# Input norm joined with the q/k/v projection, attention interleaved with the convolution, layer norm in the gate stage, down weights gathered as float32

## The diff under test

`stage_front` replaces `stage_a` and `stage_attn_proj`: the input norm of one quarter of the tokens goes on while TensorE projects q, k and v of the quarter before it. `stage_attn_conv` replaces `stage_conv` and `stage_attn_core`: TensorE's program is cut into steps of about eight convolution or projection matmuls, and after each step stands a piece of attention (scores of a head pair, four transposes, or half of the value product). PSUM banks of the projection, of the taps and of the score tiles are one where there were two, or half as large. The convolution's output goes to DRAM as float32; GpSimd adds up its sum and its sum of squares over channel blocks. `stage_gate` replaces `stage_conv_norm` and `stage_c`: two float32 matmuls for each quarter finish the sums, and the output is read back, centred by GpSimd, scaled by VectorE and passed through SiLU by ScalarE, while the first gate products run. Sigmoids become tanh of half the argument, with the factor 0.5 in other constants. The down weights are gathered whole as float32, so 128 casts are left of 160. The gate/up copy is stored and gathered in two halves of the contracted dimension, each with a semaphore of its own.

```diff
-HDN = 2 * D
-N_CASTS = 5 * NE
+HGU = KC * DE
+N_CASTS = 4 * NE
 RING = 5
-CH_CONV, CH_V, CH_K, CH_Q, CH_C, CH_M, N_CH = 0, 16, 17, 18, 26, 74, 82
...
-            self.stage_a(es)
-            self.stage_conv(es)
-            self.stage_conv_norm()
-            self.stage_attn_proj(es)
-            self.stage_attn_core()
+            self.stage_front(es)
+            self.stage_attn_conv()
             self.att_es.close()
-            self.stage_c()
+            self.stage_gate()
         with ExitStack() as es:
...
-            ex, m = divmod(self.n_precast, 5)
+            ex, m = divmod(self.n_precast, 4)
             self.n_precast += 1
-            if m < 4:
-                r0, dst, src = ex * 128 + 32 * m, self.wguB, I['w_gu']
-                pool.dma_start(out=dst[r0:r0 + 32, :].rearrange("a (b c) -> (a b) c", c=2048),
-                               in_=src[r0:r0 + 32, :].rearrange("a (b c) -> (a b) c", c=2048)).then_inc(self.s_wB[ex // 8], 16)
-            else:
-                r0, dst, src = ex * 128, self.wdnB, I['w_dnA']
-                pool.dma_start(out=dst[r0:r0 + 128, :].rearrange("a (b c) -> (a b) c", c=2048),
-                               in_=src[r0:r0 + 128, :].rearrange("a (b c) -> (a b) c", c=2048)).then_inc(self.s_wB[ex // 8], 16)
-
...
+            for tt in range(4):
+                pe_xT(tt)
+            for n in range(4):
+                pe_v(n)
+                if n > 0:
+                    pe_sum(NP * n - 1)
+                for m in range(NP):
+                    pe_qk(n, m)
+                    if m > 0:
+                        pe_sum(NP * n + m - 1)
+                    if m % 2 == 1 and n < 3:
+                        pe_xT(4 * (n + 1) + m // 2)
+            pe_sum(4 * NP - 1)
...
+        psA = self.ps(les, "psA", [128, 512])
+        psB = self.ps(les, "psB", [128, 512])
+        psC = self.ps(les, "psC", [128, 512])
+        psS = self.pss(les, "psSc", 2, [128, 2, 256])
         psT = self.pss(les, "psT", 2, [128, 4, 128])
-        psO = self.ps(les, "psO", [128, 8, 128])
...
+        steps = [(c, n, s) for c in range(9) for n in range(4) for s in range(8) if (c < 8 or s >= 4) and (c > 0 or s < 4)]
...
+        def attn_at(g):
+
+            j, k = divmod(g, 16)
+            out = []
+            if k % 2 == 0 and j < NT:
+                out.append(('score', j, k // 2))
+            if k % 2 == 1:
+                f = (k - 11) // 2 % 8
+                jj = j if k >= 11 else j - 1
+                if 0 <= jj < NT:
+                    out.append(('trans', jj, f))
+            if k in (4, 12) and j > 0:
+                out.append(('pv', j - 1, k // 12))
+            return out
+
...
+        def pe_conv(c, n, s):
+            ns = slice(n * 512, (n + 1) * 512)
+            if s < 4:
+                i = 4 * c + n
+                if s == 0 and i > 0:
+                    pe.wait_ge(u_done, i)
+                if s == 2 and i > 0:
+                    pe.wait_ge(gated, i)
+                w = self.ring_wait(CH_CONV + 2 * c + s // 2) if n == 0 and s % 2 == 0 else self.wr[(CH_CONV + 2 * c + s // 2) % RING]
+                ps = psA if s < 2 else psB
+                for kc in range(8 * (s % 2), 8 * (s % 2) + 8):
+                    m = pe.matmul(ps[:], w[:, kc, :], xnT[:, kc, ns], start=(kc == 0), stop=(kc == KC - 1))
+                if s % 2 == 1:
+                    m.then_inc(proj_a if s < 2 else proj_b, 1)
+                return
+            ch, p = c - 1, s - 4
+            i = 4 * ch + n
+            if n == 0:
+                pe.wait_ge(diag_done, 4 * ch + p + 1)
+                if p == 0:
+                    pe.wait_ge(u_done, 4 * (ch + 1))
+            if p == 0 and i > 0:
+                pe.wait_ge(evicted, i)
+            for k in range(8 * p, min(8 * p + 8, CW)):
+                m = pe.matmul(psC[:], diag[:, k, :], u[ch % 2][:, n * 512 + k:n * 512 + k + 512], start=(k == 0), stop=(k == CW - 1))
+            if p == 3:
+                m.then_inc(taps, 1)
...
+            for g in range(G_END):
+                if g < len(steps):
+                    pe_conv(*steps[g])
+                for kind, j, q in attn_at(g):
+                    if kind == 'score':
+                        pe_score(j, q)
+                    elif kind == 'trans':
+                        pe_trans(j, q)
+                    else:
+                        pe_pv(j, q)
...
+        def act_gate(c, n):
+            i = 4 * c + n
+            act.wait_ge(proj_b, i + 1)
+            if i >= 2:
+                act.wait_ge(u_done, i - 1)
+            act.activation(out=sig[i % 2][:], in_=psB[:], func=AF.Tanh, scale=0.5).then_inc(gated, 1)
+
+        def act_conv(ch, n):
+            i = 4 * ch + n
+            act.wait_ge(taps, i + 1)
+            if i >= NCV:
+                act.wait_ge(summed, 2 * (i - NCV) + 1)
+                act.wait_ge(conv_stored[i % NCV], 16 * (i // NCV))
+            act.activation(out=cv[i % NCV][:], in_=psC[:], func=AF.Identity, bias=self.pc('dwb', ch)).then_inc(evicted, 1)
+            act.wait_ge(evicted, i + 1)
+            if i >= 2:
+                act.wait_ge(summed, 2 * (i - 2) + 2)
+            act.activation(out=sq[i % 2][:], in_=cv[i % NCV][:], func=AF.Square).then_inc(squared, 1)
+
...
+        def dve_u(c, n):
+            i = 4 * c + n
+            dve.wait_ge(gated, i + 1)
+            dve.wait_ge(proj_a, i + 1)
+            if c >= 2 and n == 0:
+                dve.wait_ge(taps, 4 * (c - 1))
+            dve.scalar_tensor_tensor(out=u[c % 2][:, 30 + n * 512:30 + (n + 1) * 512], in0=sig[i % 2][:], scalar=1.0, in1=psA[:],
+                                     op0=ALU.add, op1=ALU.mult).then_inc(u_done, 1)
...
+        def pool_sum(ch, n):
+            i = 4 * ch + n
+            pool.wait_ge(evicted, i + 1)
+            if ch > 0:
+                pool.wait_ge(summed, 2 * (i - 4) + 1)
+            pool.tensor_tensor(out=sums[:, 0, n, :], in0=sums[:, 0, n, :], in1=cv[i % NCV][:], op=ALU.add).then_inc(summed, 1)
+            pool.wait_ge(squared, i + 1)
+            if ch > 0:
+                pool.wait_ge(summed, 2 * (i - 4) + 2)
...
+            for g in range(G_END):
+                if g < len(steps):
+                    c, n, s = steps[g]
+                    if s == 7:
+                        pool_sum(c - 1, n)
+                    if s == 3 and n == 3:
+                        self.ring_to(CH_CONV + 2 * c + RING + 2)
+                    if g % 16 in (1, 6, 11) or g in (45, 93, 141, 189, 237):
+                        self.precast(1)
+                if g > 0 and g % 8 == 0 and g <= 16 * NT:
+                    pool_diag((g - 8) // 16, (g // 8 - 1) % 2)
+            self.ring_to(CH_C + RING)
+
+        def sp_prog():
+            for i in range(32):
+                sp.wait_ge(evicted, i + 1)
+                sp.dma_start(out=self.convS[i // 4, i % 4], in_=cv[i % NCV][:]).then_inc(conv_stored[i % NCV], 16)
 
...
+    def gate_order(self):
+        out = []
+        for j in range(KC):
+            for n in range(4):
+                i = 4 * j + n
+                out += [(i, 0), (i, 1), (i, 3)] + ([(i, 2)] if i > 1 else [(0, 2), (1, 2)] if i == 1 else [])
+        return out
...
+        def pool_centre(n):
+            for c in range(8):
+                k = 8 * n + c
+                if c == 0:
+                    pool.wait_ge(n_mean, 2 * n + 2)
+                pool.wait_ge(cl_loaded[k % NL], 16 * (k // NL + 1))
+                pool.tensor_tensor(out=cl[k % NL][:], in0=cl[k % NL][:], in1=sums[:, 0, n, :], op=ALU.subtract).then_inc(centred, 1)
...
+            for k in range(32):
+                n, c = divmod(k, 8)
+                if k >= NL:
+                    sp.wait_ge(silu_done, k - NL + 1)
+                sp.dma_start(out=cl[k % NL][:], in_=self.convS[c, n]).then_inc(cl_loaded[k % NL], 16)
...
+        def pe_sums(n):
+            if n > 0:
+                pe.wait_ge(n_mean, 2 * n)
+                pe.wait_ge(n_var, n)
+            pe.matmul(psYc[0][:], self.ones_f[:], sums[:, 0, n, :], start=True, stop=True)
+            pe.matmul(psYc[1][:], self.ones_f[:], sums[:, 1, n, :], start=True, stop=True).then_inc(s_sum, 1)
...
+                else:
+                    if j == 0:
+                        pe.wait_ge(silu_done, 8 * (n + 1))
+                    if i == 0:
+                        pe.wait_ge(n_mean, 8)
+                        pe.wait_ge(n_var, 4)
                     for kc in range(8):
-                        m = pe.matmul(psYa[nb][:], wo[:, 8 + kc, :], oT[:, kc, ns], start=(kc == 0), stop=(kc == 7))
-                    m.then_inc(proj, 1)
+                        m = pe.matmul(psYc[nb][:], w[2][:, kc, :], aT[:, kc, ns], start=(kc == 0), stop=(kc == 7))
+                m.then_inc(proj, 1)
+                if i == 0 and kind != 2:
+                    pe_sums((1, 2, None, 3)[kind])
...
+        def act_silu(n):
+            for c in range(8):
+                k = 8 * n + c
+                act.wait_ge(scaled, k + 1)
```

(171 more changed lines are left out.)

864 lines of the change are left out of this document (387 added, 477 removed).

## The program it belongs to

```python
def reference(x, mem, ...):
    xn = rms_norm(h, norm_mix_g[l])
    ca, cb, q, k, v, gl = jnp.split(xn @ w_in[l], splits, axis=-1)
    # conformer_conv: u = ca * sigmoid(cb); causal depthwise convolution, 31 taps, 1024 channels;
    #                 silu(layer_norm(u)) @ w_conv_out
    y_conv = conformer_conv(ca, cb, ...)
    # 16 query heads, 2 key/value heads of 64; RMS norm of q and k; window of 128; relative bias; sinks
    y_attn = sliding_window_gqa(q, k, v, ...) @ w_attn_out[l]
    g = jax.nn.sigmoid(gl.reshape(B, T, N_BRANCHES, D))
    h = h + (g[:, :, 0] * y_conv + g[:, :, 1] * y_attn) @ w_mix_out[l]
    h = h + memory_cross_attention(rms_norm(h, norm_x_g[l]), rms_norm(mem, norm_mem_g[l]), ...)
    # 4 groups of 8 experts, top 2 of one group: sum of gate * (silu(x @ w_g) * (x @ w_u)) @ w_dn
    h = h + hierarchical_moe(rms_norm(h, norm_moe_g[l]), ...)
    return h
```

## Baseline

| | core 4 |
|---|---|
| span | 3638.7 us |
| PE (TensorE matmul) busy | 2802.5 us, 77% |
| DVE (VectorE) busy | 1111.7 us, 31% |
| ACT (ScalarE) busy | 848.0 us, 23% |
| POOL (GpSimd) busy | 635.0 us, 17% |
| mean granted TensorE clock, core 4 | 0.891 |
| spans of the 8 cores | 3569.7 to 3638.7 us |
| DMA packets | 105000, 597.80 MB |

### One profiled run, no edit

The page is one execution under the profiler, slowest core; times in us unless marked ns, Lnnn a source line. Parts: engine busy times, 40 slices in busy tenths (PEclk is TensorE's granted clock), DMA queues, the critical chain, the costliest instruction groups (busy, mean ns, idle before and its releaser), DMA issues.

```text
span 3638.7 us, 42919 instructions; the slowest of 8 cores (3569.7 to 3638.7 us)
## 1 busy us (share of the span) xinstructions
PE 2802.5 (77%) x14602; PEld 1385.6 (38%) x14864; DVE 1111.7 (31%) x1498; ACT 848.0 (23%) x1703; POOL 635.0 (17%) x716
## 2 busy tenths in 40 slices
PE   3999996695557999999968995774478988888840
PEld 2344442342223444444434553442234443444410
DVE  5211103324553111111124553453223322323227
ACT  5000004445553111111104332341011211111100
POOL 0000000002222121111200010001223433333310
PEclk9999998896667999999979997996789999999975
DMA  8999999999999999999996558416897699898999
GB/s 226 110 113 119 116 118 114 112 126 110 110 112 120 127 140 133 122 127 122 127 206 148 130 120 77 87 48 81 216 290 237 216 270 312 239 256 241 271 312 311
DMA packets 105000, 597.80 MB, mean 164 GB/s; under 512 B 31815, under 2 KB 48327, under 8 KB 75600
## 3 DMA queue, kind: packets, MB, share of 16 engines
q0 software_dynamic: 71264, 482.51, 75.6%
q1 hardware_dynamic: 33536, 112.54, 11.5%
HBM read 1023.25 MB, written 251.41 MB: 350 GB/s over the span
## 4 chain that ended last, share of the span: by engine, by line
PE 58%; DMA 23%; DVE 7%; issue 6%; ACT 5%; another core or an unknown queue 1%; DVEq 0%; POOL 0%; SPq 0%; ACTq 0%; POOLq 0%
DMA s_wgu<-wguB,s_widx 11%; PE p_psC L481 6%; PE p_psG L936 6%; PE p_psG L931 6%; PE p_PM L1178 4%; PE p_psGt L1879 4%; PE p_psUp L1879 4%; PE p_psQ L662 3%; ACT s_P L815 3%; PE p_psA L467 3%; PE p_psYa L944 3%; PE p_psYc L941 3%; PE p_psB L472 3%; DMA s_yyH<-ysS 3%; DMA s_wdn<-wdnB,s_widx 2%
## 5 line engine op out<-in xcount | busy, mean ns | idle before, releaser
L1879 PE MATMUL p_psGt<-s_wgu,s_XeT 128*128 x986 | 263.7, 424 | 130.9 <-DMA s_wgu<-wguB,s_widx 123.3
L936 PE MATMUL p_psG<-s_xnT,s_wr 128*128 128x512 bf16 x1002 | 231.4, 381 | 9.1 <-DMA s_wr<-w_ring 8.0
L1894 PE MATMUL p_psY<-s_wdn,s_actT 128*128 x966 | 224.0, 381 | 17.1 <-DMA s_wdn<-wdnB,s_widx 15.1
L1178 PE MATMUL p_PM<-s_wmix,s_mgt 128*128 128x512 bf16 x994 | 232.5, 386 | 4.8 <-issue 2.5
L931 PE MATMUL p_psG<-s_xnT,s_wr 128*128 128x512 bf16 x1000 | 231.2, 381 | 3.2 <-DVEq L94 2.0
L1879 PE MATMUL p_psUp<-s_wgu,s_XeT 128*128 x988 | 226.8, 379 | 1.1
L481 PE MATMUL p_psC<-s_u,s_diag 128*128 128x512 bf16 x968 | 214.5, 378 | 16.1 <-DVE s_u L511 14.8
L1962 DVE TENSOR_TENSOR s_hact<-p_psUp,s_sg 128x512 bf16<-128x512 f32 x63 | 43.6, 691 | 579.0 <-PE p_psUp L1879 579.0
L1879 PEld LDWEIGHTS p_psGt<-s_wgu,s_XeT 128*128 128x128 bf16 x1008 | 106.3, 107 | 264.3 <-issue 182.8
L976 DVE TENSOR_TENSOR s_s<-p_psYc,s_s 128x512 f32<-128x512 f32 x64 | 44.2, 691 | 521.0 <-PE p_psYc L941 521.0
L238 POOL DMA_DIRECT2D wguB<-w_gu x128 | 64.7, 510 | 620.3 <-PE p_PM L1264 191.4
(11 more groups left out here) (284 smaller groups left out, 4100.4 us busy)
## 6 DMA issues: line engine op xcount, KB each, us to landing
wguB<-w_gu POOLq DMA_DIRECT2D x128, 1024.0 KB, 38.5
s_wr<-w_ring POOLq DMA_DIRECT2D x82, 512.0 KB, 24.3
wdnB<-w_dnA POOLq DMA_DIRECT2D x32, 1024.0 KB, 38.7
s_xtA<-x SPq DMA_DIRECT2D x16, 1024.0 KB, 8.3
s_hD<-x SPq DMA_DIRECT2D x16, 1024.0 KB, 5.9
h2S<-s_hD SPq DMA_DIRECT2D x16, 1024.0 KB, 7.7
s_yyH<-ysS POOLq DMA_DIRECT2D x16, 1024.0 KB, 28.4
s_htH<-h2S SPq DMA_DIRECT2D x12, 1024.0 KB, 16.3
```

Source lines behind the costliest of these rows:

```text
L936: m = pe.matmul(psG1[nb][:], wg1[:, kc, :], xnT[:, kc, ns], start=(kc == 0), stop=(kc == KC - 1))
L1178: m = pe.matmul(out[:], mgt[t % NG3][:, kc, :], wmix[cg][:, kc, :], start=(kc == 0), stop=(kc == KC - 1))
L1879: m = pe.matmul(ps[:], XeT[i % 2][:, kc, :], wgu8[:, bass.ds(off + 2 * (kc * 2 * DE + o), 2 * DE)].bitcast(BF16), start=(kc == 0), stop=(k ...
L1894: m = pe.matmul(psY[n % 3][:], actT[i % 2][:, fc, :], wdn8[:, bass.ds(off + 2 * (fc * D + cg * 512), 1024)].bitcast(BF16), start=(fc == 0) ...
```

## A guess before measuring

TensorE sets the time where busy, and is idle or slow in layer norm, projection and attention; DMA is nearly full from 86 us. -45 - 200 - 90 + 10 + 10 + 25 = -290, so 3390 us, range 3310 to 3500.

## Timing with the edit

Run time went down by 6.6%.

The changed kernel takes 3439.91 us (median) where the kernel before takes 3681.63 us: ratio 0.9344, 95% interval 0.929 to 0.9398, so 241.7 us less. The executions that were profiled, on their slowest cores, span 3638.7 us before and 3435.5 us after. That execution of the kernel before was a short one of its kernel, so stage differences read from the two traces add up to some 40 us less than the difference of the medians. In some executions the cores of one die or of both show a lower granted clock and the time is longer (one of four of the changed kernel took 3751.91 us; without it its median is 3436.96 us), and these are left out of all that follows, which leaves two runs of one experiment and one run of another, without an interval.

A forecast was written before the change was run, and what follows sets the result against it.

The forecast's parts named there:

- attention would hide under the convolution: Merged stage: attention inside the convolution takes about 575 us instead of 466 + 308, -200 us.
- attention's work at full clock: Merged stage: attention's 167 us of TensorE work at clock 0.65 taken as about 110 us at full clock.
- the 25 I had allowed: Merged stage: 25 us of stalls where only one PSUM bank is left for each product.
- The rival that attention's chain would pace the merged stage: Merged stage at clock 0.65: 845 us instead of 774, kernel near 3720 us; chance of a slower kernel 0.04.
- The joined front: Input norm and q/k/v projection overlap: about 195 us instead of 242, -45 us.
- The layer norm: Sums move to GpSimd; a gate-stage prologue of about 35 us stays exposed instead of 125, -90 us.
- The DMA ahead of the experts: Nearly full DMA from 86 us on; 32 casts dropped, 8 MB convolution output stored and read back faster: +10 us.
- The mixing and cross-attention stage: Cross-attention stage: extra casts moved there cost +10 us.
- The expert stage: Other half of down weights read as float32, twice the bytes; halved gate/up loads give part back: +25 us.

## Afterwards

### Why the prediction was right, and where its terms were off

The main cause of the 241.7 us is that attention's matmuls now stand between those of the convolution. Attention alone took 308 us for 167 us of matmuls at clock 0.65, with 141 us of waits, most of them for a chain over other engines; the convolution took 466 us, of which TensorE was busy 439. Together they take 600 us, with TensorE busy 574 us at clock 0.98. So 142 of the 174 us are idle time of TensorE (168 us before, 26 after), and 32 us are busy time of its matmuls (606 us before, 574 after), which now run at clock 0.98 throughout. With attention's steps put after the convolution's again, and the casts spread over both parts, the gates began 205 us later (1010.2 instead of 805.1 us, medians of the cores) and the kernel took 3648.57 us instead of 3439.91.

That gain needs another part of the change: the 32 casts of half of the down weights are left out, and these weights are gathered as float32. The two parts, each alone and both:

| | 32 down casts kept | 32 down casts left out |
|---|---|---|
| all stages as before | 3681.6 us | 3747.3 us (ratio 1.019) |
| stages joined and interleaved, gate/up weights in halves | 3616.9 us (ratio 0.979) | 3439.9 us (ratio 0.934) |

If the two effects did not depend on each other, they would give almost nothing together (0.979 x 1.019 = 0.997, within about 0.016). In the stages as before, the casts cost nothing: with 22 casts fewer the gate stage stayed at 676 us. In the shorter stages they cost their full DMA time: with the 32 casts put back, the cross-attention began 275 us later, at 1916.7 instead of 1642.1 us, and 32 casts at the measured 8.5 us are 272 us. That is no earlier than in the kernel before (1911.7 us), so the whole gain ahead of the experts was gone, into waits for the convolution's output and for ring loads.

Point by point:

- That attention would hide under the convolution, for -200 us, was right; it was -174 us on the slowest cores. The term that was too small was attention's work at full clock, which I took as its busy time times the clock, 110 us. The matmuls of one block of 16 steps take 8 x 0.63 + 8 x 0.22 + 2 x 0.55 = 7.9 us at full clock, or 126 us for 16 blocks, which is 16 of the missing 26 us; the waits in the stage come to 26 us, close to the 25 I had allowed. The Trainium skill, "TensorE: Matmul & The Clock Gate", section "Back-to-back issue gap", gives N / 2.4 + 2.5 ns for one matmul on a warm array, 216 ns for 512 columns; the taps here are 1.74 us for eight, 217 ns. The same section's lower figure of about 131 ns for a stream with a weight load for each matmul is not reached here, and the measurement decides.
- The rival that attention's chain would pace the merged stage, and that the clock would stay at 0.65, for 845 us, did not happen: the stage's waits on the softmax chain are under 8 us. A head pair's probabilities are transposed eleven steps after its scores; a step lasts 2.2 us on average between the convolution's matmuls and 1.3 us with attention alone, so the chain has 25 us instead of 14. How much of attention's old length was the low clock is open. With attention alone and useless matmuls added, the clock rose from 0.54 to 0.95 and the part only fell from 347 to 337 us, but the added matmuls took 157 us of TensorE's busy time themselves while attention's own fell from 231 to 106.
- The joined front was forecast at -45 us and came to -41.
- The layer norm was forecast at -90 us with 35 us of it exposed; it came to -60 us. TensorE is also busy 681 us in the gate stage instead of 663. It waits 58.5 us at the start of that stage, 34.3 us of it for the second block of the convolution's output, whose eight tiles land 24 to 30 us after their issue while three casts of 1 MB are under way. The loads come from SyncE and the casts from GpSimd. The Trainium skill, "DMA: Bandwidth & Descriptors", section "Issuing engines are not separate DMA queues", says that they run on the same 16 engines and interleave; the runs agree, as with those casts moved away the wait was 31.0 us. But a wait of 33.6 us for the read-back of the merged activations appeared at the start of the mixing, and the kernel was no faster (3459 and 3469 us). Part of this term is thus the full DMA, which I had booked at +10 us for all stages ahead of the experts.
- The DMA ahead of the experts at +10 us was close for the kernel as it is, but for a reason that I had not given its weight: 32 casts less are 272 us of DMA time, and without that the sum would have been wrong by most of the gain.
- The mixing and cross-attention stage was forecast at +10 us and grew by 28 us (630 to 658, medians of the cores). The forecast put its growth down to extra casts, and the stage does hold 21 instead of 10, with its DMA share up from 0.54 to 0.71 on the slowest cores. The casts alone do not explain it. In the kernel before with all down weights gathered as float32 the stage had no cast at all and took 662 us. Part of the difference can be the short execution of the kernel before; the cause stays open.
- The expert stage was forecast at +25 us and grew by 52 us. The term that was too small is what it costs to read the other half of the down weights (32 MB as bfloat16) as float32 in a queue that was 88.8% busy: 77 us in the kernel before with that part alone, 72 us between the changed kernel and the one with half of the weights cast again. The halves of the gate/up weights give back about 27 us, by one run without them.

The sum was -290 us and the result -241.7, inside the range. The four terms for attention, the layer norm, the cross-attention stage and the experts were all estimated too well, by 26, 30, 18 and 27 us, 101 us together. Stage by stage the two traces show -191 us and not -241.7, so the sum was further off in its terms than in its total: the total is compared with medians, and the stages with a short execution of the kernel before. That the number came within 48 us is in part luck.

### What to carry to other kernels

A stage in which TensorE is half idle for a chain over other engines is worth putting between the matmuls of a stage that has only matmuls. The gain is the idle time, read from busy time and length, and what the matmuls save in busy time at the higher clock; here it was 142 and 32 us. But background DMA work that was free under the long stages is not free under the short ones: add up its engine time (here 8.5 us for each MB cast from DRAM to DRAM) and compare it with the new length of the stages before counting the gain. In this full queue, moving three casts only moved the wait.

### What the runs showed of the hardware

- A DMA share of 0.96 does not say that the DMA sets the time, and does not say that it has room: 22 casts of 1 MB fewer left the gate stage at 676 us with share 0.68, and 32 more in shorter stages cost 275 us.
- Casting 1 MB of bfloat16 from float32 in DRAM to DRAM took 8.5 us of the 16 engines. In stretches filled with such casts 110 to 130 GB/s are moved; in the expert stage, which gathers to the on-chip memory, about 250 to 270 GB/s.
- Gathering 1 MB as float32 with the cast on the way instead of as bfloat16 cost the expert stage 72 to 77 us for 32 experts, so an estimated 2.3 to 2.4 us each.
- Useless matmuls of 157 us of busy time raised the granted clock of attention alone from 0.54 to 0.95, and its own matmuls then took 106 us instead of 231; its length fell by only 10 us of 347, since the added matmuls take TensorE's time too and 74 us of waits remain.
